# Hybrid streaming encoder step: the sample's weighing moved behind the last turns, output tiles redistributed between them

## The diff under test

On TensorE two output tiles stand ahead of the sample's turn instead of one, and the other tiles are dealt anew; the sample's weighing goes from behind the sample's turn to behind turn 7, right ahead of weighings 2 and 3; the sample's transposition back goes behind these, with output tile 6 last. ScalarE's copies follow the same order.

```diff
             scores(2)
             scores(3)
-            out_pool((0,))
+            out_pool((0, 1))
             sample_turn()
-            out_pool((1,))
+            out_pool((2, 3))
+            turn(4)
+            out_pool((4, 5))
+            turn(5)
+            turn(6)
+            out_pool((7,))
+            turn(7)
             sample_weigh()
-            out_pool((2,))
-            turn(4)
-            out_pool((3,))
-            turn(5)
-            out_pool((4,))
-            turn(6)
-            turn(7)
-            out_pool((5,))
+            weigh(2)
+            weigh(3)
             sample_back()
             out_pool((6,))
-            weigh(2)
-            weigh(3)
-            out_pool((7,))
...
             exps(4)
+            exps(5)
             act.wait_ge(ts_mm, 1)
             copy(pts[:, 0:CACHE], turned(0, 0, CACHE)).then_inc(ts_put, 1)
-            exps(5)
-            act.wait_ge(pvs_mm, 1)
-            copy(weighed_s[:, :], ps[:, 5, 0:P]).then_inc(weighed_put, 1)
             exps(6)
             turned_put(4)
             exps(7)
             turned_put(5)
             turned_put(6)
             turned_put(7)
+            act.wait_ge(pvs_mm, 1)
+            copy(weighed_s[:, :], ps[:, 5, 0:P]).then_inc(weighed_put, 1)
+            put_heads(2)
+            put_heads(3)
             act.wait_ge(back_mm, 1)
             for e in range(2):
...
                 copy(mix[rows(e), 0:PAIRS, 0:OWN_S], own).then_inc(sample_put, 1)
-            put_heads(2)
-            put_heads(3)
             load_table(ACT.Sqrt)
```

## The computation

```python
h = rmsnorm(x, g_mix_pre)
qkvu = h @ w_in                                   # q, k, v, u: 512 columns each
# prompt: chunk-band attention, own chunk and 8 before; sample: 512 cached frames and 32 new ones
s = q @ k.T * ATTN_SCALE + rel_bias[clipped distance]
attn = softmax(s) @ v                             # 8 heads of 64
pool = multiscale_pool(u) * pool_scale            # trailing means of 2, 4, 8, 16 frames, a map per group
x += rmsnorm(concat([attn, pool]) @ w_out, g_mix_post)
x += rmsnorm(square(relu(rmsnorm(x, g_ff_pre) @ w_ff1)) @ w_ff2, g_ff_post)
x += rmsnorm(sigmoid(x @ w_ple_gate) * (p @ w_ple), g_ple_post)
```

## Where the time went without the edit

| | |
|---|---|
| time, median of 3 executions | 261.92 us (261.4 to 262.2) |
| profiled execution: its time, its span | 261.37 us, 259.3 us |
| TensorE matmul busy | 253.1 us (98%) |
| VectorE, ScalarE, GpSimd busy | 87.9, 66.7, 29.4 us |
| granted TensorE clock | 1.000 on this core, 0.996 to 1.000 on all |
| moved by DMA | 61.87 MB, mean 239 GB/s |
| cores' spans | 258.2 to 259.3 us |

### One profiled run, no edit

The page is one execution under the profiler, slowest core; times in us unless marked ns, Lnnn a source line. Parts: engine busy times, 40 slices in busy tenths (PEclk is TensorE's granted clock), DMA queues, the critical chain, the costliest instruction groups (busy, mean ns, idle before and its releaser), DMA issues.

```text
span 259.3 us, 4864 instructions; the slowest of 8 cores (258.2 to 259.3 us)
## 1 busy us (share of the span) xinstructions
PE 253.1 (98%) x2089; PEld 241.4 (93%) x2089; DVE 87.9 (34%) x198; ACT 66.7 (26%) x131; POOL 29.4 (11%) x43
## 2 busy tenths in 40 slices
PE   8899999999999999999999999999999999999993
PEld 7678889999899969999999999999999999999992
DVE  3699691017362065039051000000000000026554
ACT  3597370012140466421102000000000000014142
POOL 3049100003900000200700000000000000000000
PEclk9999999999999999999999999999999999999999
DMA  7999899878079129999999999999999999100002
GB/s 134 275 319 305 288 280 310 250 210 231 15 235 273 45 52 248 321 317 342 330 332 336 303 312 338 353 332 330 335 300 317 325 355 336 75 0 0 3 0 83
DMA packets 22100, 61.87 MB, mean 239 GB/s; under 512 B 4128, under 2 KB 6688, under 8 KB 21824
## 3 DMA queue, kind: packets, MB, share of 16 engines
q1 hardware_dynamic: 21792, 61.41, 75.3%
q10 hardware_dynamic: 288, 0.16, 0.2%
HBM read 60.30 MB, written 1.26 MB: 237 GB/s over the span
## 4 chain that ended last, share of the span: by engine, by line
PE 91%; DMA 3%; DVE 2%; SPq 1%; issue 0%; ACT 0%; DVEq 0%
PE ps L699 33%; PE ps L842 22%; PE ps L580 6%; PE ps L480 4%; PE ps L481 4%; PE ps L482 4%; DMA x_raw<-x_t 3%; PE ps L547 2%; PE ps L543 2%; PE ps L550 2%; PE ps L640 2%; PE ps L629 2%; PE ps L611 1%; PE ps L764 1%; PE ps L501 1%; DVE prob L1159 1%
## 5 line engine op out<-in xcount | busy, mean ns | idle before, releaser
L699 PE MATMUL ps<-xg,w_raw 128*128 128x132 f32 x592 | 70.6, 276 | 0.0
L699 PEld LDWEIGHTS ps<-xg,w_raw 128*128 128x128 f32 x592 | 68.4, 190 | 0.1
L842 PE MATMUL ps<-hid,w_raw 128*128 128x132 f32 x512 | 61.2, 276 | 0.0
L842 PEld LDWEIGHTS ps<-hid,w_raw 128*128 128x128 f32 x512 | 59.3, 190 | 0.0
L1281 DVE SCALAR_TENSOR_TENSOR hr<-ps,rf 128x264 f32<-128x264 f32 x16 | 6.7, 432 | 73.0 <-PE ps L699 72.5
L1021 ACT ACTIVATE hid<-hr 128x264 f32<-128x264 f32 x16 | 6.6, 423 | 74.9 <-DVE hr L1281 74.9
L480 PE MATMUL ps<-xs,w_part 128*128 128x336 f32 x64 | 20.6, 322 | 0.0
L481 PE MATMUL ps<-xs,w_part 128*128 128x336 f32 x64 | 20.3, 317 | 0.0
L482 PE MATMUL ps<-xs,w_part 128*128 128x336 f32 x64 | 20.2, 316 | 0.0
L580 PE MATMUL ps<-xg_own,w_raw 128*128 128x132 f32 (+1 forms) x128 | 16.3, 289 | 0.0
L580 PEld LDWEIGHTS ps<-xg_own,w_raw 128*128 128x128 f32 x128 | 16.2, 190 | 0.0
(11 more groups left out here) (151 smaller groups left out, 286.2 us busy)
## 6 DMA issues: line engine op xcount, KB each, us to landing
w_raw<-w_stream SPq DMA_DIRECT2D x94, 512.0 KB, 18.6
bias<-bias_p SPq DMA_DIRECT2D x8, 320.0 KB, 5.0
x_raw<-x_t SPq DMA_DIRECT2D x6, 346.0 KB, 10.5
v_raw<-w_stream SPq DMA_DIRECT2D x4, 256.0 KB, 6.6
v_raw<-w_stream SPq DMA_DIRECT2D x2, 512.0 KB, 10.4
kc<-cache_k SPq DMA_DIRECT2D x1, 1024.0 KB, 8.9
vc<-cache_v SPq DMA_DIRECT2D x1, 1024.0 KB, 11.9
xa<-x_t SPq DMA_DIRECT2D x1, 528.0 KB, 15.0
```

What stands on the lines that cost most here:

```text
L699: mm = pe.matmul(out, w[:, k, :], right(k), start=(first and k == ks[0]), stop=(last and k == ks[-1]), skip_group_check=shared)
L842: mm = pe.matmul(out_at(1, m), w[:, k, :], hid[:, KT * c + k, :], start=(opens and k == 0), stop=(closes and k == KT - 1), skip_group_chec ...
```

## Forecast, written ahead of the run

TensorE was taken to bound the kernel, its rows almost without a gap. Minus 0.5, minus 0.1 and plus 0.1 gave 0.5 us off 261.92: 261.4 us, range 260.8 to 262.1.

## Timing with the edit

Run time went up by 1.6%.

| | before | after |
|---|---|---|
| time, median of 4 executions | 262.06 us (261.4 to 262.88) | 266.20 us (265.68 to 267.07) |
| ratio | | 1.0164 (1.0128 to 1.0201) |
| span of the slowest core | 259.3 us | 263.6 us |
| spans of the eight cores | 258.2 to 259.3 us | 259.5 to 263.6 us |
| granted clock, mean of a core | 0.996 to 1.000 | 0.991 to 0.999 |

A forecast was written before the change was run, and what follows sets the result against it.

The forecast's parts named there:

- twelve tiles of about 1.6 us are queued from 97.0 [...] and nothing starves.: Weight stream: tiles queued from 97.0 us feed the engines to about 116 while its nineteenth tile waits for the sample's weighing.
- The slots held back by the sample's weighing: Weight stream: its nineteenth tile waits for that weighing 6 us later, 104.8 instead of 98.7 us, at no cost.
- The gap ahead of the sample's turn: TensorE after output tile 0: the turn waits for VectorE's sixth maximum; two tiles ahead close the gap, minus 0.5 us.
- The sample's transposition back: TensorE: its wait for the last turned copy, some 0.1 to 0.2 us, vanishes behind the weighing; counted as minus 0.1 us.
- The narrow margins at turns 5 to 7: TensorE's waits for the eighth maximum, reciprocal and scaling: all fit with 0.2 to 0.4 us spare; charged plus 0.1 us.
- The way to the other side: Turns 5 to 7 and the sample's last copies miss margins by some 0.4 us each: 262.8 us; slower by over 0.3%: 0.09.

## Looking back

### Why the prediction was wrong

The main cause of the measured slowdown is a wait of TensorE for the weights of output tile 7. The new order wants them at about 102.3 us of the span, 6 us earlier than before (108.1), and they land at 103 to 105.5 us depending on the core; on the slowest core TensorE stands idle for 3.3 us. Moving only that tile back to the end gives 261.5 us; moving only the issue of its transfer forward, by about 10.5 us, with the order of compute untouched, gives 260.9 us, beside 266.2 us for the change.

- **The step that failed: "twelve tiles of about 1.6 us are queued from 97.0 [...] and nothing starves."** The prediction asked of the weight stream only whether it would run dry while the last six slots wait for the sample's weighing, and took the mean rate of the full stream for the tiles ahead. It never set the landing of each tile against its new first use, and so put the wait at nothing. Tile 7, the second of the twelve, was issued at 97.5 us behind two bias transfers, two stores and tile 6, and landed 7.6 us later in the trace of before as well (105.1 us), where it was wanted at 108.1. The change moved its use to 102.3. The trace of before held the landing and the old use.
- **The slots held back by the sample's weighing** were expected to cost nothing, and this was right. In the changed kernel the queue waited 2.7 to 5.3 us for the weighing, and no matmul behind output tile 7 waited for weights on any core. When the queue was made to hold all later tiles until tile 7 had landed, for 6.1 to 7.3 us, none did either. The weighing itself ended at 110.3 us on the slowest core instead of the 104.8 forecast, because the wait for tile 7 and the half clock stood ahead of its end.
- **The gap ahead of the sample's turn, put at 0.5 us:** the mechanism was right. With the changed order and the weights of tiles 6 and 7 issued early, the gap is gone and the kernel takes 260.87 us against 261.55 before. The interval of the ratio is 0.9942 to 1.0010, but the mean span of the cores fell by 0.8 us with a standard error of 0.1, so the order does gain, somewhat more than the 0.5 us forecast for the whole change. With output tile 1 moved ahead of the sample's turn in the old order and nothing else, a gap of 0.73 us opened ahead of the sample's weighing and the kernel took 261.90 us against 261.68.
- **The sample's transposition back, put at 0.1 us:** it starts 2.34 us after the start of the last two weighings, just as output tile 7 did before in that place, so the short gap that it had behind an output tile is gone. No run prices this by itself.
- **The narrow margins at turns 5 to 7,** said to hold with 0.2 to 0.4 us to spare and charged with 0.1 us: turn 5 waited for the eighth maximum on one core of the changed kernel, 0.43 us, and on one core of the kernel with early tiles, 0.16 us; turns 6 and 7 show no wait in either, apart from tile 7's. The term was about right.
- **The way to the other side** that the prediction named was missed margins of 0.4 us each, giving 262.8 us. The real one was a transfer, and the range up to 262.1 us had no room for it.
- **What was not foreseen: the clock.** TensorE was idle for 2.0 to 3.5 us; on four of eight cores the granted clock then fell to 0.50 (1.2 GHz) and came back between 107 and 111 us, and the same work took 6.9 instead of 5.4 us. The Trainium skill, "TensorE: Matmul & The Clock Gate", section "What's actually happening", has the array run at 1.2 GHz when it has been idle; this trace agrees on four cores, while the other four kept 2.4 GHz. With ten extra matmuls in the wait the clock stayed at 1.00 on all eight cores in that stretch; the kernel's time did not fall measurably (266.16 us), since it is that of the slowest of eight cores, whose transfers land at different times and one of which was 2.5 us behind already. The clock's share of the 4.1 us is therefore not settled: 1.5 us on the cores that it hit, by the trace.

The slowest core of the profiled execution sums up so: its wait of 3.3 us and the clock's 1.5 us, less the gap that was closed, 0.5 us, are 4.3 us; the slowest spans differ by 263.6 - 259.3 = 4.3 us. These are two different cores. Held against itself, from the start of output tile 0 on, the core that is slowest after the change lost 4.5 us.

### What to carry to other kernels

When a block of matmuls moves earlier on a TensorE that never waits, list for each operand that comes by transfer its issue, its landing and its new first use, before summing the gaps that close: an operand that no row shows as a wait may be only 3 us early, as tile 7 was here (landed at 105.1, wanted at 108.1). An in-order issue queue hides such deadlines: here the weights stood behind bias transfers that wait for VectorE's maxima, though their slots had been free for some 10 us (issued as soon as that, at 86.5 instead of 97.0 us, both tiles landed in time), so moving the two issues ahead was the part that made the new order pay. And a filler tile is worth its place only where its own inputs are there.

### What the runs showed of the hardware

- Two transfers of 512 KB in a row took 4.4 and 5.5 us from issue to landing when issued at 86.5 and 86.9 us into nearly idle transfer engines (0.03 busy from 86 to 87 us), and 3.4 to 5.8 us over the eight cores. On the slowest core of the change the same two took 6.6 and 8.0 us when issued at 97.0 and 97.5 us behind two biases of 320 KB and two small stores. Between 97 and 101 us that core's transfer engines were busy 0.64 to 0.98 of the time and moved only 125 to 283 GB/s, where the steady stream moves 314 to 344 between 112 and 180 us.
- Holding back the ten weight tiles that follow output tile 7's in the queue made the transfer of tile 7 0.9 us shorter on one core (7.05 instead of 7.97 us) and did not change the mean of tile 7's start over the cores (104.5 us both). The Trainium skill, "DMA: Bandwidth & Descriptors", section "Queues, rings and completion order", says that each transfer engine consumes descriptors in ring order; by that rule tiles issued later take little from an earlier one, and the runs agree.
- A wait of TensorE of 2.0 to 3.5 us halved its clock on some cores and not on others: core 2 kept it after 3.02 us, core 6 lost it after 2.73 us. With the later tiles held back, core 4 lost it after a wait of only 1.87 us and core 5 kept it after 2.21 us, so the length of the wait alone did not decide.
